# Prefix log decay in a gated linear attention layer: transposed, scanned by VectorE and turned back, in place of ones and triangle matmuls

## What was changed

The low-rank projection now gives the transposed result: channels on the partitions, tokens along the row, in two halves of 128 channels. VectorE forms the log decay as before, now transposed, and sums it along the tokens with tensor_tensor_scan, once for each half, starting from the last element of the tile before. The prefix tokens are handed over in reversed order within each tile, so that a scan sums over the later ones. The sums are stored one place to the right, in a row of 129 elements; GpSimd copies the last element into the first place of the other buffer. TensorE transposes the two halves back into the same PSUM bank. The triangle constant, la_sum and one of the two la buffers are gone.

```diff
--- before.py
+++ after.py
@@ -67,7 +67,7 @@
     _at += _w
 NVEC = _at
 
-C_ID, C_TRI, C_CEN, C_MASK, C_SCAN, NCONST = 0, P, 2 * P, 3 * P, 4 * P, 4 * P + OUTW
+C_ID, C_CEN, C_MASK, C_SCAN, NCONST = 0, P, 2 * P, 3 * P, 3 * P + OUTW
 
 
 SLABS = []
@@ -148,8 +148,8 @@
     "mod_acc mod_sum scale1_ready shift_done c_spread wk_hi_done wk_lo_done shb_ready bias_done bias_ready "
     "sqw_done sqw_sum msw_done lnw_done rstdw hx_done h_mod h_masked h_hi h_lo "
     "hi_pool hi_act lo_dve lo_pool "
-    "sumsq ln_pre rstd_pre a_done kk_done t_done at_ready z_done z_abs z_exp z_ln la_done la_sum "
-    "l_done e_done kn_done km_hi km_lo acck b_done k1_done k1_ready kt_shift kh_done "
+    "sumsq ln_pre rstd_pre a_done kk_done t_done at_ready z_done z_abs z_exp z_ln la_done "
+    "scanned carried turned_done e_done kn_done km_hi km_lo acck b_done k1_done k1_ready kt_shift kh_done "
     "slab_done zt_done zt_read zt_exp zt_ln log_decay cum_ready ref_ready ref_exp last_ready exps_ready "
     "alr sg_ready u_ready tap product part qk_in v_in vt_done v_ready s0_done state_ready kt_done kt_ready score_done sc_ready "
     "kv_done o_done o_sq o_scaled oss_ready o_ln o_rstd o_gated o_hi o_lo gate_in gate_ready "
@@ -199,6 +199,7 @@
         km_lo = [sb(f"km_lo{i}", [P, 256], F32R) for i in range(2)]
         s_hi, s_lo = km_hi, km_lo
         decay = sb("decay", [P, 2, NCH])
+        run = [sb(f"run{i}", [P, 2, P + 1]) for i in range(2)]
 
 
         arena_at = -(-nc.sbuf_base // 32) * 32
@@ -227,9 +228,8 @@
 
         dec, kn = ([tile(2 * i), tile(2 * i + 1)] for i in range(2))
         kk = [tile(12 + 2 * i, NKA + 1) for i in range(2)]
-        zt, la, acck = tile(6), [tile(7), tile(8)], tile(9)
+        zt, la, acck = tile(6), tile(7), tile(9)
         bias = tile(10, NKA)
-        la_sum = arena[:, place["state"]:place["state"] + 256]
 
         c_b = arena[:, place["conv"]:place["conv"] + D].rearrange("p (k n) -> p k n", k=KD)
 
@@ -365,15 +365,16 @@
                 pool.wait_ge(*hi_done(s))
                 nc.gpsimd.tensor_tensor(lo, r, hi.bitcast(F32), ALU.subtract).then_inc(sem["lo_pool"], 1)
 
-            nc.gpsimd.memset(la_sum[:, :], 0.0).then_inc(sem["la_sum"], 1)
+            nc.gpsimd.memset(run[0][:, :, 0:1], 0.0).then_inc(sem["carried"], 1)
             nc.gpsimd.memset(acck[:, :], 0.0).then_inc(sem["acck"], 1)
             round_hi(0)
             for n in range(NPRE):
                 if n < NPRE - 1:
 
-                    pool.wait_ge(sem["l_done"], n + 1)
-                    pool.wait_ge(sem["la_sum"], n + 1)
-                    nc.gpsimd.tensor_tensor(la_sum[:, :], la_sum[:, :], la[n % 2][:, :], ALU.add).then_inc(sem["la_sum"], 1)
+                    pool.wait_ge(sem["scanned"], 2 * n + 2)
+                    if n:
+                        pool.wait_ge(sem["turned_done"], n)
+                    nc.gpsimd.tensor_copy(run[1 - n % 2][:, :, 0:1], run[n % 2][:, :, P:P + 1]).then_inc(sem["carried"], 1)
                 pool.wait_ge(sem["kn_done"], n + 1)
                 pool.wait_ge(sem["acck"], n + 1)
                 nc.gpsimd.tensor_tensor(acck[:, :], acck[:, :], kn[n % 2][:, :], ALU.add).then_inc(sem["acck"], 1)
@@ -515,10 +516,11 @@
                 dst = ps[7][:, 0:256]
                 if n:
                     pe.wait_ge(sem["e_done"], n)
-                    pe.wait_ge(sem["la_sum"], n + 1)
-                    mm(dst, ones[:, :], la_sum[:, :], start=True, stop=False)
-                pe.wait_ge(sem["la_done"], n + 1)
-                mm(dst, const[:, C_TRI:C_TRI + P], la[n % 2][:, :], start=(n == 0), stop=True).then_inc(sem["l_done"], 1)
+                pe.wait_ge(sem["scanned"], 2 * n + 2)
+                pe.wait_ge(sem["carried"], n + 1)
+                for half in range(2):
+                    last = nc.tensor.transpose(dst[:, half * P:(half + 1) * P], run[n % 2][:, half, 0:P], const[:, C_ID:C_ID + P])
+                last.then_inc(sem["turned_done"], 1)
 
             def prefix_state(n, first, last):
 
@@ -581,7 +583,9 @@
                         pe.wait_ge(sem["la_done"], n)
                     else:
                         pe.wait_ge(sem["alpha_in"], 16)
-                    mm(ps[6][:, 0:256], a_t[:, :], alpha[:, :], start=True, stop=True).then_inc(sem["z_done"], 1)
+                    for half in range(2):
+                        last = mm(ps[6][:, half * P:(half + 1) * P], alpha[:, half * P:(half + 1) * P], a_t[:, :], start=True, stop=True)
+                    last.then_inc(sem["z_done"], 1)
 
 
             pe.wait_ge(sem["alr"], 1)
@@ -853,7 +857,7 @@
                     token_stats(n + 1)
                 if n:
 
-                    act.wait_ge(sem["l_done"], n)
+                    act.wait_ge(sem["turned_done"], n)
                     A(dec[(n - 1) % 2][:, :], ps[7][:, 0:256], ACT.Exp, scale=1.0 / GATE).then_inc(sem["e_done"], 1)
                 if n == 5:
 
@@ -1163,9 +1167,17 @@
                 if n < NPRE:
 
                     dve.wait_ge(sem["z_ln"], n + 1)
+                    if n:
+                        dve.wait_ge(sem["scanned"], 2 * n)
+                    V.scalar_tensor_tensor(la[:, :], ps[6][:, 0:256], 0.0, zt[:, :], ALU.min, ALU.subtract).then_inc(sem["la_done"], 1)
+                    dve.wait_ge(sem["la_done"], n + 1)
                     if n >= 2:
-                        dve.wait_ge(sem["la_sum"], n)
-                    V.scalar_tensor_tensor(la[b][:, :], ps[6][:, 0:256], 0.0, zt[:, :], ALU.min, ALU.subtract).then_inc(sem["la_done"], 1)
+                        dve.wait_ge(sem["turned_done"], n - 1)
+                        dve.wait_ge(sem["carried"], n)
+                    for half in range(2):
+                        V.tensor_tensor_scan(run[b][:, half, 1:P + 1], ones[:, :], la[:, half * P:(half + 1) * P],
+                                             run[1 - b][:, half, P:P + 1] if n else 0.0, ALU.mult, ALU.add)\
+                            .then_inc(sem["scanned"], 1)
                 if n >= 2 and left:
                     mod_tile(left.pop(0))
             dve.wait_ge(sem["const_in"], 32)
@@ -1470,12 +1482,11 @@
 def constants():
 
     i = np.arange(P)
-    later = i[:, None] > i[None, :]
     causal = (i[:, None] <= i[None, :]) & (i[:, None] // CHUNK == i[None, :] // CHUNK)
     scan = np.ones((P, OUTW))
     scan[:, [c for c, _ in CHUNKS]] = 0.0
     eye = np.eye(P)
-    return np.concatenate([eye, later, eye - 1.0 / P, causal, scan], 1).astype(np.float32)
+    return np.concatenate([eye, eye - 1.0 / P, causal, scan], 1).astype(np.float32)
 
 
 def kernel(**inputs):
@@ -1502,9 +1513,9 @@
     maps = []
     for core in range(CORES):
         start = core * OWN
-        pre = before[start + W0:start + W0 + PRE].reshape(NPRE, P, D)[::-1]
+        pre = before[start + W0:start + W0 + PRE].reshape(NPRE, P, D)[::-1, ::-1]
         window = before[start + PRE:start + PRE + W]
-        valid = (np.arange(PRE) + start >= PRE + EDGE).reshape(NPRE, P)[::-1].T.astype(np.float32)
+        valid = (np.arange(PRE) + start >= PRE + EDGE).reshape(NPRE, P)[::-1, ::-1].T.astype(np.float32)
         inside = np.full((P, 1), core > 0, np.float32)
         vec = np.concatenate([columns(x[n]) for n in ("norm1_g", "norm2_g", "ada_b", "gla_norm_g", "b_alpha", "conf_dw_b",
                                                       "conf_gn_g", "conf_gn_b", "conf_pw_b", "ffn_dw_b", "final_g",
```

## What the kernel has to compute

```python
h = modulate(rms_norm(x, norm1_g[l]), sh1, sc1)
q, k, v, g_out, a_lr, u = jnp.split(h @ w_in[l], SPLITS, axis=-1)
log_a = jax.nn.log_sigmoid(a_lr @ w_alpha[l] + b_alpha[l]) / GATE_NORMALIZER   # (2048, 256)
# recurrence of each head, 64 key by 128 value channels:
#   S_t = diag(exp(log_a_t)) S_{t-1} + k_t^T v_t,   o_t = q_t S_t
```

## The kernel as it stood

| | before |
|---|---|
| time, median of 3 runs | 547.52 us (546.17 to 549.33) |
| profiled execution: span of the slowest core | 554.5 us (cores from 540.4) |
| TensorE (PE) busy | 483.3 us, 87% |
| VectorE (DVE) busy | 430.6 us, 78% |
| ScalarE (ACT) busy | 257.5 us, 46% |
| GpSimd (POOL) busy | 184.5 us, 33% |
| chain that ended last | PE 35%, DVE 29%, ACT 5%, issue 2% |
| line of the triangle matmul, first and last start | 53.4 us and 165.1 us |

### Profiler output for the unedited kernel

The page is one execution under the profiler, slowest core; times in us unless marked ns, Lnnn a source line. Parts: engine busy times, 40 slices in busy tenths (PEclk is TensorE's granted clock), DMA queues, the critical chain, the costliest instruction groups (busy, mean ns, idle before and its releaser), DMA issues.

```text
span 554.5 us, 9066 instructions; the slowest of 8 cores (540.4 to 554.5 us)
## 1 busy us (share of the span) xinstructions
PE 483.3 (87%) x3478; PEld 457.7 (83%) x3478; DVE 430.6 (78%) x703; ACT 257.5 (46%) x479; POOL 184.5 (33%) x120
## 2 busy tenths in 40 slices
PE   1886989989977959789797958999999999999993
PEld 1875878879967959689786948899999999999993
DVE  1644788978966898999668576999999996868754
ACT  5236867778632717044285434333333443334234
POOL 1000582223810013200013461636364654544402
PEclk9997999998988969798799997999999988888886
DMA  8999587877862334022252541456665775454002
GB/s 225 329 341 330 161 214 251 254 276 228 298 229 77 115 113 122 31 54 100 76 190 77 155 149 39 152 196 240 214 241 180 262 228 186 139 175 147 2 0 77
DMA packets 27420, 95.25 MB, mean 172 GB/s; under 512 B 3297, under 2 KB 4594, under 8 KB 27122
## 3 DMA queue, kind: packets, MB, share of 16 engines
q1 hardware_dynamic: 27378, 94.68, 52.0%
HBM read 93.62 MB, written 1.05 MB: 171 GB/s over the span
## 4 chain that ended last, share of the span: by engine, by line
PE 35%; DVE 29%; ACT 5%; issue 2%; DVEq 0%; ACTq 0%
PE ps L454 11%; DVE w_lo L1073 11%; PE ps L456 11%; PE ps L455 11%; DVE arena L1204 5%; DVE arena L1087 3%; DVE arena L1430 2%; ACT w_hi L796 1%; DVE h_lo L1325 1%; DVE arena L1434 1%; ACT arena L1050 1%; DVE km_hi L1323 1%; PE ps L731 1%; DVE hx L1222 1%; DVE km_lo L1325 1%
## 5 line engine op out<-in xcount | busy, mean ns | idle before, releaser
L454 PE MATMUL ps<-h_hi,w_hi 128*128 128x258 f32 (+1 forms) x584 | 179.2, 307 | 32.6 <-DVE w_lo L1073 17.3
L1073 DVE TENSOR_TENSOR w_lo<-raw,w_hi 128x1024 fp32r<-128x1024 f32 (+1 forms) x100 | 163.4, 1660 | 19.5 <-ACT w_hi L796 17.5
L455 PE MATMUL ps<-h_lo,w_hi 128*128 128x258 f32 (+1 forms) x584 | 175.7, 301 | 0.0
L456 PE MATMUL ps<-h_hi,w_lo 128*128 128x258 f32 (+1 forms) x584 | 175.5, 300 | 0.0
L454 PEld LDWEIGHTS ps<-h_hi,w_hi 128*128 128x128 f32 x584 | 121.6, 208 | 37.7 <-issue 19.2
L366 POOL TENSOR_TENSOR w_lo<-raw,w_hi 128x1024 fp32r<-128x1024 f32 x27 | 69.9, 2590 | 180.5 <-ACT w_hi L796 180.5
L455 PEld LDWEIGHTS ps<-h_lo,w_hi 128*128 128x128 f32 x584 | 122.0, 209 | 0.0
L456 PEld LDWEIGHTS ps<-h_hi,w_lo 128*128 128x128 f32 x584 | 121.9, 209 | 0.0
L796 ACT ACTIVATE w_hi<-raw 128x1024 fp32r<-128x1024 f32 (+1 forms) x104 | 104.1, 1031 | 6.8 <-DMA raw<-in_xt 6.7
L454 PE MATMUL ps<-km_hi,w_hi 128*128 128x256 f32 x288 | 87.1, 302 | 1.4 <-DVE w_lo L1073 1.3
L455 PE MATMUL ps<-km_lo,w_hi 128*128 128x256 f32 x288 | 83.3, 289 | 0.0
(11 more groups left out here) (185 smaller groups left out, 659.9 us busy)
## 6 DMA issues: line engine op xcount, KB each, us to landing
raw<-in_ada SPq DMA_DIRECT2D x48, 512.0 KB, 5.8
raw<-in_wup SPq DMA_DIRECT2D x44, 512.0 KB, 4.5
raw<-in_wdown SPq DMA_DIRECT2D x22, 512.0 KB, 4.7
raw<-in_win SPq DMA_DIRECT2D x20, 512.0 KB, 4.2
raw<-in_xt SPq DMA_DIRECT2D x14, 512.0 KB, 6.8
raw<-in_xp SPq DMA_DIRECT2D x14, 512.0 KB, 8.0
raw<-in_wout SPq DMA_DIRECT2D x8, 512.0 KB, 4.8
resid<-in_xw SPq DMA_DIRECT2D x1, 1152.0 KB, 13.3
```

The source lines that it names most:

```text
L454: mm(dst, wh, xh, start=start, stop=False)
L455: mm(dst, wh, xl, start=False, stop=False)
L456: return mm(dst, wl, xh, start=False, stop=stop)
L1073: V.tensor_tensor(w_lo[SLOT[s]][:, 0:n], raw_of(SLABS[s])[:, 0:n], w_hi[SLOT[s]][:, 0:n].bitcast(F32), ALU.subtract).then_inc(sem["lo_dve" ...
```

## Measured

Run time went up by 1.1%.

The changed kernel took 555.52 us (553.5 to 555.7, 3 runs) against 547.52 us before; the ratio of the two is 1.0109, with a 95% interval from 1.0056 to 1.0162, so about 6 us slower. A second comparison on another occasion gave 1.0124 (1.0056 to 1.0191).

The account below looks back on a forecast made before the run. No engine alone was taken to bound the prefix: TensorE-bound tiles give back 3 to 4 us, the others lose 2 to 3 us, the smaller constant gives a few tenths; net about -1 us, so 546.8 us, range 542.5 to 552.0.

Parts of the forecast that it names:

- the scans' time on VectorE: Prefix loop, VectorE: two added scans of 128 elements, 0.7 to 0.8 us a tile, 10 to 11 us in all.
- the sum: Prefix loop: TensorE-bound tiles, perhaps half, give back 3 to 4 us; the others lose 2 to 3 us; net about -1 us.
- a longer path from the log decay to TensorE: Prefix loop: scans stand between log decay and transposes; 0.3 us longer net in turns where TensorE's weight load already waited.
- What bounds the loop: Prefix: no engine alone is the bound; TensorE busy 19.75 of 20 us in one stretch, VectorE 18.22 in another.
- TensorE's waits for the log decay: Prefix loop: TensorE's weight load was said to have waited 3.8 us for the log decay in 12 tiles.
- TensorE's saving: Prefix loop, TensorE: two transposes replace two matmuls, 0.4 to 0.6 us a tile; 3 to 4 us given back overall.
- The pair of transposes: Prefix loop, TensorE: two 128-column transposes in place of the ones and triangle matmuls, costing 0.3 to 0.5 us.
- The length of a scan: Prefix loop, VectorE: a 128-element scan takes about 0.35 us, scaled by size from 682 ns for 258 elements.
- The relief by GpSimd: Prefix loop: GpSimd's add of 1077 ns a tile becomes a two-column copy that no longer runs beside VectorE.
- The strongest way to the other side: Prefix loop: VectorE paces most tiles, its work also freeing stream buffers; 13 times 0.5 us more, 553 us; slower given 0.30.
- the smaller constant there: Start of the kernel: a constant half as large gives a few tenths of a microsecond.

## Afterwards

### Why the prediction was wrong

I forecast 546.8 us, no change that matters, within 542.5 to 552.0 us; it is 555.5 us, 1.1% slower. The main cause is VectorE's time: two scans of 0.86 to 0.97 us a tile in a loop in which VectorE was at work for about 18 of 20 us. The changed kernel with the transposes freed from the scans took 554.1 us with them and 547.9 us without them, 6.3 us by the ratios, with some 2.6 us either way. The same two scans put into the kernel before, read by nobody, made it 1.2% slower.

**What the added time costs.** This is the step that failed. I had the scans' time on VectorE nearly right, 10 to 11 us in all; read from one turn of before and one with the scans, it is 0.88 us a tile, some 11.4 us over 13. But the sum charged only 0.3 us for half of the tiles, 2 to 3 us, as a longer path from the log decay to TensorE, and put the rest at nothing. The path was not the price: freed from the scans, TensorE's wait ahead of the transposes fell from 14.7 to 3.3 us on one core, and the loop did not become shorter (114.7 us, and 113.5 us with the wait). What is paid is VectorE's row itself, 6.3 us, about half of the added time. A second pair of scans a tile cost 5.3 us more, again about half of the 9.8 us that it adds to that row.

Part of the price hangs on where the scans stand. Moved behind the adaLN product that ends VectorE's turn, they cost 3.0 us less, with 2.2 us either way. That product gives a buffer back to the stream, but the move also spared a wait of 0.1 us a tile and shortened GpSimd's copy from about 1.03 to 0.19 us. With one more buffer in the stream the loop with the scans was still 5.4 to 6.2 us longer than the one without the change. So why the place matters is open.

**What bounds the loop.** I said that no engine alone does, and that what burdens VectorE costs something only in some turns. Half of the scans' time was indeed absorbed. But VectorE was closer to the bound than I took it to be: one of its turns, of 8.16 us, had 0.38 us of waiting in it, and on one core it waited for 9.7 of 96 us. TensorE showed nearly 20 of 20 us busy, but such a figure holds overlap and waiting; after the change it showed 16 us in the same stretch. I also read TensorE's waits for the log decay as 3.8 us in 12 tiles; the group holds 13 tiles, and the waits came in five of them.

**TensorE's saving.** I put 3 to 4 us on the shorter matmuls. The kernel with the whole change but the scans was 1.5 us faster than the kernel before (ratio 0.9972, interval 0.9938 to 1.0006, so from 3.4 us faster to 0.3 us slower). The pair of transposes took 0.41 us, as I had put it, so what was too large is the share of the tiles in which TensorE's work is paid.

**The length of a scan.** I scaled 682 ns for 258 elements down to 0.35 us for 128; it measured 0.48 us. Two in a row took 0.86 us, as the records overlap, against my 0.7 to 0.8 us, so this is a small part of the miss. The two scans at the start of the loop, which begin from the constant zero like the long one, took 412 ns, so that 682 less 412 over 130 elements is 2.08 ns an element, and about 0.15 us are fixed; a start value read from a tile adds 0.07 us. The Trainium skill, page "DVE: opcode table, instruction layouts, handler registers and perf-mode slots", section 6 on the datapath, says that the built-in tensor_tensor_scan runs at half throughput. The trace agrees: two other instructions of VectorE, the log decay of 256 elements at 411 ns and the adaLN product of 1024 at some 1215 ns, differ by 1.05 ns an element, half of 2.08, though they are not of one kind and do not read the same memories.

**The relief by GpSimd.** I expected that a copy of two columns would no longer run beside VectorE. It took 966 ns in the mean and 1099 ns at the median, where the add that it replaced had a mean of 1077 ns, since it stood behind VectorE's product. One product of VectorE, that of the decayed keys, did become shorter, from a mean of 632 to 482 ns on one core; but it was as short in the kernel before with the scans added, where GpSimd's add was still there, so the copy is not the reason. Any relief lies within the 1.5 us above.

**The strongest way to the other side**, that VectorE sets the pace of most tiles, at 0.5 us for 13 tiles, 553 us, was named and was the right mechanism as to VectorE's time: 6.3 us are 0.48 us a tile. That it does so because its splits and products free the stream's buffers is not shown. It was given 0.30 for slower.

Open are the exact price of TensorE's wait for the scans (2.0 us, with 4.1 us either way), why about half of VectorE's added time is not paid, why the place of the scans matters, and the start of the loop: I had given the smaller constant there a few tenths of a microsecond, and in the profile of the changed kernel the loop begins 1.4 us later. VectorE's busy time in the loop rose from 81.50 to 85.08 of 90 us with the second pair of scans, so waiting took up a part.

### What to carry to other kernels

Ask of each engine of a loop how much it waits, and not only how busy it is: an engine that waits for a tenth of the time can set the pace of much of a loop in which another engine looks fuller. Here work moved from matmuls to such an engine cost about half of its time, while the saving on TensorE bought little; and the same work cost less in one place of the engine's row than in another, so the place is worth a run. A wait that grows on one engine is no cause until a run without it is faster.

### What the runs showed of the hardware

GpSimd's copy of 128x2 took 188 ns at its shortest and 1099 ns at the median. In one turn it starts at 111.55 us, 0.15 us after VectorE's adaLN product with two inputs from SBUF, and ends at 112.65 us, as that product ends at 112.60 us. With the scans moved behind that product all copies took 187 to 189 ns in the mean of each core. The Trainium skill, page "SBUF — State Buffer", section "SBUF: two separate sides", calls the port pair that the two engines share an exclusive lock, held for a whole instruction, behind which the other "fully blocks"; the trace agrees with its 188 and 1099 ns. In the other direction single scans of 456 ns at the shortest took up to 1018 ns, in turns in which GpSimd was adding up squares beside them.
